# One ScalarE eviction for both orders of a matrix power, and the last passes in the order out, out, w1, w2, w1, w2

**Profile.** One profiled execution on the slowest core, in us unless ns is written; L12 is line 12 of the kernel. 1 busy time (PEld: TensorE's weight loads), 2 busy tenths in 40 slices (PEclk: granted clock), 3 DMA queues, 4 the chain that ended last, 5 costly groups with the idle time before them and its releaser, 6 DMA issues.

```text
span 2816.8 us, 39596 instructions; the slowest of 8 cores (2807.1 to 2816.8 us)
## 1 busy us (share of the span) xinstructions
PE 2254.1 (80%) x12370; PEld 1205.0 (43%) x12370; DVE 1301.4 (46%) x3457; ACT 888.3 (32%) x2104; POOL 474.6 (17%) x784
## 2 busy tenths in 40 slices
PE   2177777777777777788988565999999677999996
PEld 1144545454545454555333122444444223444442
DVE  3146676666676767675777845121000342211003
ACT  1145454545454545453444324111000023110000
POOL 1113222322222222222000000111111001111110
PEclk7577686758585858597899567999999888999998
DMA  8943535353535353535333044799899866999995
GB/s 208 172 79 56 80 48 82 48 76 48 80 50 80 50 80 49 82 56 84 63 61 59 21 103 84 129 153 153 147 152 150 204 110 100 153 152 149 150 150 126
DMA packets 126806, 287.05 MB, mean 102 GB/s; under 512 B 11504, under 2 KB 59888, under 8 KB 126608
## 3 DMA queue, kind: packets, MB, share of 16 engines
q0 software_dynamic: 63504, 230.91, 51.0%
q1 hardware_dynamic: 63104, 53.61, 9.3%
HBM read 498.43 MB, written 16.92 MB: 183 GB/s over the span
## 4 chain that ended last, share of the span: by engine, by line
PE 64%; DVE 19%; issue 7%; ACT 5%; DMA 4%; DVEq 0%; POOL 0%; SPq 0%; ACTq 0%; POOLq 0%
PE ps_f L1424 35%; PE ps_f L717 9%; PE ps_i L856 5%; PE ps_j L865 3%; DMA wb<-w_ada 3%; PE ps_j L862 2%; DVE chr L1206 2%; DVE chp L1204 2%; DVE oo L1151 2%; DMA x<-xT 2%; PE ps_s L818 2%; DVE sab L1137 1%; PE ps_s L817 1%; PE ps_k L1403 1%; DVE sa L1138 1%
## 5 line engine op out<-in xcount | busy, mean ns | idle before, releaser
L717 PE MATMUL ps_f<-hT,wb 128*128 128x512 bf16 x1792 | 478.4, 407 | 0.8 <-DVE modT L1289 0.8
L1424 PE MATMUL ps_f<-h,wb 128*128 128x512 bf16 x2048 | 446.3, 381 | 31.2 <-ACT h L1464 31.2
L1424 PE MATMUL ps_f<-rt,wb 128*128 128x512 bf16 x2048 | 446.9, 379 | 3.4 <-DVE rt L1501 3.4
L1424 PEld LDWEIGHTS ps_f<-h,wb 128*128 128x128 bf16 x2048 | 201.2, 98 | 276.3 <-issue 37.4
L1424 PEld LDWEIGHTS ps_f<-rt,wb 128*128 128x128 bf16 x2048 | 200.3, 98 | 245.5 <-issue 4.3
L1394 POOL DMA_DIRECT2D wb<-w x256 | 135.1, 528 | 850.3 <-PE ps_f L1424 838.6
L920 ACT ACTIVATE chq<-ps_i 128x256 fp32r<-128x256 f32 x320 | 122.4, 383 | 456.8 <-PE ps_i L856 456.8
L1501 DVE TENSOR_TENSOR rt<-rl 128x512 bf16<-128x512 f32 x128 | 88.7, 693 | 362.7 <-ACT rl L1470 362.7
L717 PEld LDWEIGHTS ps_f<-hT,wb 128*128 128x128 bf16 x1792 | 165.2, 104 | 166.3 <-issue 37.4
L856 PE MATMUL ps_i<-chq,chp 128*128 128x128 f32 x512 | 141.6, 368 | 108.5 <-DVE chr L1206 55.1
L1505 DVE COPY ft<-ps_f 128x512 f32<-128x512 f32 x32 | 22.1, 692 | 428.2 <-PE ps_f L1424 428.2
(11 more groups left out here) (271 smaller groups left out, 3497.4 us busy)
## 6 DMA issues: line engine op xcount, KB each, us to landing
wb<-w POOLq DMA_DIRECT2D x256, 512.0 KB, 6.8
wb<-w_ada POOLq DMA_DIRECT2D x96, 512.0 KB, 9.0
wb<-w_in POOLq DMA_DIRECT2D x56, 512.0 KB, 6.6
bc<-scr_fm SPq DMA_DIRECT2D x128, 128.0 KB, 8.7
wb<-w_out POOLq DMA_DIRECT2D x32, 512.0 KB, 7.8
x<-xT SPq DMA_DIRECT2D x4, 2048.0 KB, 34.6
x<-xT SPq DMA_DIRECT2D x2, 4096.0 KB, 28.2
y<-ft SPq DMA_DIRECT2D x32, 256.0 KB, 2.4
```

The source lines that it names most:

```text
L717: ins = e.matmul(PS[bank][:], wb(i)[:, kc, :], hT[:, kc, tk], start=kc == 0, stop=kc == 15)
L1424: ins = e.matmul(PS[BK[j]][:], wb(i)[:, kc, :], rhs, start=kc == 0 and kq == 0, stop=kc == 15 and (kind != 'w2' or kq == 3))
```

**Timings so far.**

- timed runs, us: 2890.0, 2822.63, 3071.22
- the profiled execution's own time, us: 2818.37
- its span on the slowest core, us: 2816.8
- spans of the eight cores, us: 2807.1 to 2816.8
- PE busy: 2254.1 us (80%)
- VectorE (DVE) busy: 1301.4 us (46%)
- ScalarE (ACT) busy: 888.3 us (32%)
- chain that ended last: PE 64%, DVE 19%, issue 7%, ACT 5%, DMA 4%

**Computes.**

```python
h = rmsnorm(x, pre1) * (1.0 + scale1) + shift1
mix, states = mixer(h, ...)          # gated DeltaNet (8 heads) and mLSTM (4 heads), both directions, then @ w_out
x = x + gate1 * rmsnorm(mix, post1)
h = rmsnorm(x, pre2) * (1.0 + scale2) + shift2
f = jnp.square(jax.nn.relu(h @ w1)) @ w2
x = x + gate2 * rmsnorm(f, post2)

# in gated_delta_chunked, for every chunk of 64 tokens:
a_mat = lower + jnp.eye(CHUNK)       # lower is strictly lower triangular
sol = lax.linalg.triangular_solve(a_mat, rhs, left_side=True, lower=True, unit_diagonal=True)
```

**Modification.** In the mixer, both orders of the next power go to bank i (256 columns each) and ScalarE evicts all 512 columns with one instruction into one buffer, CQP. Bank j holds Q·R alone, VectorE only adds it to R, and Q·R waits for the sum of the step before by its own counter.

In the last passes the order is out (half 0), out (half 1), w1 and w2 of half 0, w1 and w2 of half 1. The norms of half 0 run during out of half 1, those of half 1 during w1 of half 0, the h2 of half 1 is made during w2 of half 0, and the last norm of half 0 runs during w1 of half 1. X1 holds both halves; yT is reused for half of the squared activations, and w2 waits for them in four parts. The last norm of half 1 stays at the end.

```diff
+FPASS = [('out', 16, 0), ('out', 16, 1), ('w1', 64, 0), ('w2', 16, 0), ('w1', 64, 1), ('w2', 16, 1)]
...
-    CHQ = [sbs("chq%d" % i, [128, 2, 128], F32) for i in range(2)]
-    CHP = [sbs("chp%d" % i, [128, 2, 128], F32) for i in range(2)]
+    CQP = [sbs("cqp%d" % i, [128, 2, 2, 128], F32) for i in range(2)]
...
# pe_mix
                     else:
                         e.wait_ge(sem('i_ev'), 6 * m + k - 1)
-                        e.wait_ge(sem('j_ev'), 7 * m + k - 1)
-                        P, Q = CHP[(k - 1) % 2], CHQ[(k - 1) % 2]
...
+                        P, Q = CQP[(k - 1) % 2][:, 1], CQP[(k - 1) % 2][:, 0]
...
+                    for d in range(2):
+                        if k <= 4:
+                            ins = e.matmul(PS['i'][:, 256 + d * 128:384 + d * 128], Q[:, d, :].bitcast(F32R), P[:, d, :].bitcast(F32R),
+                                           start=True, stop=True)
                     if k <= 5:
                         ins.then_inc(sem('i_mm'), 1)
-                    for d in range(2):
-                        if k <= 4:
-                            ins = e.matmul(PS['j'][:, d * 128:d * 128 + 128], Q[:, d, :].bitcast(F32R), P[:, d, :].bitcast(F32R),
+                    if k >= 2:
+                        if k > 2 or m >= 1:
+                            e.wait_ge(sem('j_ev'), 6 * m + k - 2)
+                        for d in range(2):
+                            ins = e.matmul(PS['j'][:, d * 128:d * 128 + 128], Q[:, d, :].bitcast(F32R), R[:, d, :].bitcast(F32R),
                                            start=True, stop=True)
...
# act_mix
-                    e.activation(CHQ[k % 2][:].bitcast(F32R), PS['i'][:, 0:256].rearrange("p (d n) -> p d n", d=2), AF.Copy
+                    w = 2 if k <= 4 else 1
+                    e.activation(CQP[k % 2][:, 0:w].rearrange("p a d n -> p (a d n)").bitcast(F32R), PS['i'][:, 0:256 * w], AF.Copy
                                  )._wait_ge(sem('i_mm'), 6 * m + k).then_inc(sem('i_ev'), 1)
...
# dve_mix
-                    if k <= 4:
-                        ins = e.tensor_copy(CHP[k % 2][:].bitcast(F32R), ps[:, 0])
...
# pe_ffn
+        for c in range(16):
+            block('out', c, 1)
+            if c == 0:
+                e.wait_ge(sem('sq_o'), 16)
+                norm_part('k', 15)
+            if 2 <= c <= 9:
+                for q in (2 * c - 4, 2 * c - 3):
+                    e.wait_ge(sem('sq_x'), q + 1)
+                    norm_part('i', q)
+        for c in range(64):
+            if c == 0:
+                e.wait_ge(sem('h2'), 16)
+            block('w1', c, 0)
...
# dve_ffn
+        for c in range(16):
+            evac(MIX1[:, c, :], ('out', c, 1))
+            if c == 0:
+                e.wait_ge(sem('rvf'), 1)
+                e.wait_ge(sem('xres0'), 16)
+            if c < 8:
+                x1_part(2 * c, 0)
+                x1_part(2 * c + 1, 0)
+            if c == 11:
+                e.wait_ge(sem('rvf'), 2)
+            if c >= 11:
+                for q in range(3 * c - 33, 3 * c - 30):
+                    h2_part(q, 0)
+        h2_part(15, 0)
```

More of the change, by code:

```diff
@@ L118, in weight_order @@
                     w.append((('ada', ADA1 + 8 * it + j), at))
[L119 to L122, removed]
+    for kind, cnt, hf in FPASS:
+        w += [((kind, c, hf), (10 ** 6, 0)) for c in range(64 if kind == 'w2' else cnt)]
     return w
@@ L204, in close_scope @@
             g.__exit__(None, None, None)
-    CF = sb("cf", [128, NCF], F32)
     PR = sb("prmt", [128, NPRM], F32)
@@ L219, in build @@
     scopes.append([])
+    CF = sbs("cf", [128, NCF], F32)
     hT = sbs("hT", [128, KC, NT], BF16)
@@ L326, in build @@
     scopes.append([])
-    X1 = sbs("x1", [128, KC, NH], F32)
-    RT = sbs("rt", [128, 64, NH], BF16)
+    X1 = sbs("x1", [128, KC, NT], F32)
+    H2 = sbs("h2", [128, KC, NH], BF16)
     RV = sbs("rv", [128, NH], F32)
@@ L331, in build, with RT @@
     RL = [sbs("rl%d" % i, [128, NH], F32) for i in range(2)]
+    FT = sbs("ft", [128, KC, NH], F32)
     scopes.append([])
-    MIX = sbs("mix", [128, KC, NH], F32)
+    MIX1 = sbs("mix1", [128, KC, NH], F32)
     close_scope()
-    scopes.append([])
-    H2 = sbs("h2", [128, KC, NH], BF16)
+    RTB = sbs("rtb", [128, 32, NH], BF16)
     close_scope()
-    FT = sbs("ft", [128, KC, NH], F32)
-    close_scope()
+    MIX = [FT, MIX1]
+    def RT(c):
+        return yT[:, c // 2, c % 2 * 512:c % 2 * 512 + 512] if c < 32 else RTB[:, c - 32, :]
     PS = {n: nc.alloc_psum_tensor("ps_" + n, [128, 512], F32)
@@ L675, in pool_mix @@
                     if n >= 2:
-                        e.wait_ge(sem('j_ev'), 7 * (n - 2) + 3)
+                        e.wait_ge(sem('j_ev'), 6 * (n - 2) + 1)
                     e.wait_ge(sem('kq_sb'), n + 1)
@@ L803, in pe_mix @@
                     if ci == 0:
-                        e.wait_ge(sem('j_ev'), 7 * m + 7)
+                        e.wait_ge(sem('j_ev'), 6 * m + 6)
                     for d in range(2):
@@ L846, in pe_mix @@
                             e.wait_ge(sem('i_ev'), 6 * m)
-                            e.wait_ge(sem('j_ev'), 7 * m)
-                        P, Q, R = MLR[p][:, 0], MLR[p][:, 1], MLR[p][:, 2]
+                        P, Q = MLR[p][:, 0], MLR[p][:, 1]
                     else:
                         e.wait_ge(sem('i_ev'), 6 * m + k - 1)
-                        e.wait_ge(sem('j_ev'), 7 * m + k - 1)
-                        P, Q = CHP[(k - 1) % 2], CHQ[(k - 1) % 2]
-                        R = MLR[p][:, 2] if k == 2 else CHR[(k - 1) % 2]
+                        P, Q = CQP[(k - 1) % 2][:, 1], CQP[(k - 1) % 2][:, 0]
+                    R = MLR[p][:, 2] if k == 2 else CHR[(k - 1) % 2][:]
                     for d in range(2):
@@ L857, in pe_mix @@
                                            start=True, stop=True)
+                    for d in range(2):
+                        if k <= 4:
+                            ins = e.matmul(PS['i'][:, 256 + d * 128:384 + d * 128], Q[:, d, :].bitcast(F32R), P[:, d, :].bitcast(F32R),
+                                           start=True, stop=True)
                     if k <= 5:
                         ins.then_inc(sem('i_mm'), 1)
-                    for d in range(2):
-                        if k <= 4:
-                            ins = e.matmul(PS['j'][:, d * 128:d * 128 + 128], Q[:, d, :].bitcast(F32R), P[:, d, :].bitcast(F32R),
+                    if k >= 2:
[3 more added lines that the diff above has]
+                            ins = e.matmul(PS['j'][:, d * 128:d * 128 + 128], Q[:, d, :].bitcast(F32R), R[:, d, :].bitcast(F32R),
                                            start=True, stop=True)
[L864 to L867, removed]
+                        ins.then_inc(sem('j_mm'), 1)
                 if 0 <= m < NA and k == 7:
@@ L871, in pe_mix @@
                     e.wait_ge(sem('i_ev'), 6 * m + 5)
-                    e.wait_ge(sem('j_ev'), 7 * m + 6)
+                    e.wait_ge(sem('j_ev'), 6 * m + 5)
                     for d in range(2):
@@ L1199, in dve_mix @@
                 if 0 <= m < NA and k <= 6:
-                    e.wait_ge(sem('j_mm'), 7 * m + k)
-                    ps = PS['j'][:].rearrange("p (a d n) -> p a d n", a=2, d=2)
-                    R = MLR[m % 2][:, 2] if k == 2 else CHR[(k - 1) % 2][:]
-                    if k <= 4:
-                        ins = e.tensor_copy(CHP[k % 2][:].bitcast(F32R), ps[:, 0])
[L1205 to L1209, removed]
+                    if k >= 2:
+                        e.wait_ge(sem('j_mm'), 6 * m + k - 1)
+                        ps = PS['j'][:, 0:256].rearrange("p (d n) -> p d n", d=2)
+                        R = MLR[m % 2][:, 2] if k == 2 else CHR[(k - 1) % 2][:]
+                        dst = CHR[k % 2][:].bitcast(F32R) if k <= 5 else TTB[:]
+                        e.tensor_tensor(dst, R, ps, ALU.add).then_inc(sem('j_ev'), 1)
                 if 0 <= m < NA and k == 7:
@@ L1214, in dve_mix @@
                     e.tensor_copy(WT[m % 2][:], PS['j'][:, 0:256].rearrange("p (d n) -> p d n", d=2)
-                                  )._wait_ge(sem('j_mm'), 7 * m + 7).then_inc(sem('j_ev'), 1)
+                                  )._wait_ge(sem('j_mm'), 6 * m + 6).then_inc(sem('j_ev'), 1)
                 if 0 <= n < NA:
@@ L1357, in build @@
     BK = ['f0', 'f1', 'f2']
-    FF0 = WI[('out', 0, 0)]
     GRP = {}
     gcount = [0, 0, 0]
[L1361 to L1366, removed]
+    for kind, cnt, hf in FPASS:
+        for c in range(cnt):
+            j = len(GRP) % 3
+            GRP[(kind, c, hf)] = (j, gcount[j])
+            gcount[j] += 1
     def last_block(g):
@@ L1370, in last_block, with half @@
         return WI[(kind, 4 * c + 3 if kind == 'w2' else c, hf)]
+    def half(hf):
+        return slice(hf * NH, hf * NH + NH)
     def sp_ffn(e):
@@ L1377, in sp_ffn @@
         for hf in range(2):
-            tk = slice(hf * NH, hf * NH + NH)
```

(216 more changed lines are left out.)

**Predicted.** The prediction took the slots as bound by a loop through TensorE, an eviction and back, and the last passes by TensorE, which stops for norms. 2820 - 50 - 99 gives 2671; it predicted 2672 us, range 2610 to 2735.

**After the run.** Change in run time: -5.8%.

After the change the median of four runs is 2654.62 us (2647.59 to 2684.7), against 2857.52 us before (2822.63 to 3071.22, four runs). The ratio is 0.9421 with a 95% interval of 0.9293 to 0.955: faster. In some executions the cores of one die or of both show a lower granted clock than the others and the time is longer; the ratios here leave such executions out, while a median can hold them.

The account below looks back on a forecast made before the run.

Parts of the forecast that it names:

- 50 us in the mixer: DeltaNet slots: one 512-column ScalarE eviction replaces the ScalarE and VectorE pair; 50 us saved over the whole stage.
- 99 us in the last passes: Last passes: norms move inside the other half's pass, so TensorE's stops go; about 99 us saved, final norm stays.
- The three stops: Last passes: TensorE stops for norms in stretches of 43, 31 and 42 us; the 116 us go, with exceptions.
- 11 us for norm products: Last passes: about 11 us of the 116 us remain, as norm products that move into the passes.
- 6 us for a rest at the first w1 pass: First w1 pass: some 6 us of the 116 us remain, since it still waits for the last pieces of h2.
- The feared rival: Passes and slots: starved TensorE and a ScalarE bottleneck give back everything, about 2820 us; chances same 0.04, slower 0.01.
- The other half of that rival: DeltaNet slots: ScalarE becomes the new bottleneck, helping give back everything; chances same 0.04, slower 0.01.
- the first two waits: Slots: TensorE's waits at the next product ending on chr and chp, 50.3 and 17.1 us; about two thirds saved.
- the third: Slots: the state product's wait for oo, 87.8 us; a little of it should go because VectorE is freer.

**Why the prediction was right, and where it was small.**

The forecast was 2672 us in a range of 2610 to 2735, from a sum of 50 us in the mixer and 99 us in the last passes. The change measured 2654.62 us in the median; its two quickest runs are 173 us below the kernel before, where the sum had 149. The main cause is that TensorE no longer stops for three groups of norms in the last passes: with that part alone the kernel took 2722.61 instead of 2820.49 us, 98 us less. The other part, one ScalarE eviction in the mixer, gave 75 us alone (2745.85 us), and the two add up to the 173 us.

**The last passes (99 us forecast, 98 measured) went as reasoned.** The three stops took 43, 31 and 42 us, 116 together. From that I took 11 us for norm products that move into the passes and 6 us for a rest at the first w1 pass. In the trace after, TensorE is busy for 900.3 of the 903 us of the four long passes, and what is left of the stops is one wait of 4.9 us for h2. When one stop was put back, with both norms of the second half gathered in it and the order of the passes kept, the kernel took 2678.5 us against the 2648 us of the change's two quickest runs, and the passes grew by 32 us around a 37 us stretch. After the short stop that is left, TensorE runs at its lower clock for a while, as the timeline of core 5 shows (start us, us, what, and the wait before), and two windows behind the wait (stretch, busy us of PE, PEld, DVE, ACT, POOL, granted clock, DMA share, GB/s):

```profile
1712.45 9.77 PE L1415 MATMUL ps_f<-h,wb 128*128 128x512 bf16 x32 [4.89 <-ACT h L1489]
```

```profile
1712.45:1717.00 4.55, 4.55 (x11) 1.58 (x12) 0.00 (x0) 0.00 (x0) 0.00 (x0) 0.50 0.12 24
1722.20:1740.00 17.80, 17.80 (x85) 8.02 (x83) 3.46 (x5) 5.57 (x10) 2.64 (x5) 1.00 0.85 142
```

Right behind the wait the granted clock is 0.50, from 1722 us on it is 1.00. The 32 products take 9.77 us, where 16 at the full clock take 3.45, so 6.9 for 32. A wait of 5 us thus costs nearly 8, where the forecast had 6. The Trainium skill, page "TensorE: Matmul & The Clock Gate", section "What's actually happening", says that the slow state is the default and that activity releases it; these rows agree.

**The feared rival did not come.** A weight stream without pauses, with the x loads and the output stores on top, could have starved TensorE. The chain of what ended last after the change does name weight loads of 15 and 17 us. But the chain follows a load back over its whole flight (start us, us, what; core 2):

```profile
1634.43 14.99 DMA wb<-w_out
...
1653.71 17.02 DMA wb<-w_out
```

TensorE's own waits for weight blocks on the same core, from 1585 us to the end, sum to 4.6 us (total us, times, longest):

```profile
PE ps_f L1415 <- ACT h L1489: 4.9, 1, 4.9
PE ps_f L1415 <- DMA wb<-w: 2.5, 6, 0.6
PE ps_f L1415 <- DMA wb<-w_out: 2.1, 3, 0.9
```

The other half of that rival, ScalarE as the slots' new bottleneck, came in part: TensorE's wait for ScalarE's eviction more than doubled (25.4 to 57.3 us), but the slots became shorter all the same.

**The mixer (50 us forecast, 72 of slots and 75 of time measured) was under-sized.** The term of the sum was "about two thirds of the first two waits plus a little of the third". The first two are the waits of the power product that ended on VectorE, 67 us in 1000 us of slots; the third is the state product's wait for oo, a copy on VectorE beside the state updates, 87.8 us. As waits this came out about as reckoned: the first two went, while the wait for ScalarE's eviction rose from 25.4 to 57.3 us, so their net is about 35 us, and the third fell a little, to 83.7 us (in a stretch of slots 3% shorter). What the sum held at nothing is a change in TensorE's own busy time, and there 26 us went on core 5, as the windows below show.

What caused the gain is for the greater part the work taken from VectorE. With 109 us of useless copies put back in front of the sums, and nobody waiting for them, the kernel took 2700 us and the slots lost 51 of the 72 us; with 124 us of useless adds behind the sums, so that no sum came later, it took 2687 us and the slots lost 35. Making the power product wait for the sum again (2656.76 us) cost the slots only 10 us. With the adds, TensorE's waits for the state updates that stand behind them on VectorE grew (oo and vn together from 94.5 to 113.4 us between 300 and 1240 us). With the copies, the smaller part of the loss is waits; how VectorE's work comes to lengthen TensorE's products is not shown. These experiments overlap, and I do not split the last 10 to 20 us further.

Nor does the gain show in one wait. These are the windows of core 5 in the slots, before and then after (stretch, busy us of PE, PEld, DVE, ACT, POOL, granted clock, DMA share, GB/s):

```profile
300.00:1240.00 940.00, 739.87 (x4637) 496.47 (x4637) 624.93 (x1811) 447.84 (x1226) 240.25 (x359) 0.71 0.39 65
```

```profile
300.00:1240.00 940.00, 768.35 (x5063) 525.14 (x5061) 599.28 (x1721) 523.57 (x1307) 244.48 (x386) 0.74 0.45 69
```

TensorE idled 200.1 of the 940 us before the change and 171.7 after, and its granted clock was 0.71 before and 0.74 after. Over the whole of the slots of core 5 the windows are these: before, after, with the copies put back, and with the adds put behind (columns as above):

```profile
218.80:1327.60 1108.80, 874.59 (x5574) 587.09 (x5573) 732.58 (x2135) 526.49 (x1420) 281.59 (x421) 0.72 0.41 66
222.20:1260.70 1038.50, 848.49 (x5573) 579.72 (x5572) 656.01 (x1882) 575.73 (x1420) 268.69 (x421) 0.73 0.46 71
222.90:1312.30 1089.40, 881.55 (x5573) 588.91 (x5572) 731.46 (x2135) 576.26 (x1420) 272.95 (x421) 0.72 0.41 67
224.90:1297.30 1072.40, 858.69 (x5573) 580.43 (x5572) 746.56 (x2134) 576.41 (x1420) 281.65 (x421) 0.73 0.47 68
```

TensorE's idle time is 234, 190, 208 and 214 us in these four, and its busy time, for the same products, 875, 848, 882 and 859 us. Some 44 of this core's 70 us are idle time, and 26 are the same work done in less time. Of the 51 us that the copies cost, 18 are idle time and 33 are longer products. The projection products, which hardly wait for anyone, show it best (busy us, mean ns | idle before), after the change and with the copies put back:

```profile
L720 PE MATMUL ps_f<-hT,wb 128*128 128x512 bf16 x1057 | 284.8, 399 | 1.0 <-DMA wb<-w_in 1.0
L720 PE MATMUL ps_f<-hT,wb 128*128 128x512 bf16 x1057 | 300.0, 416 | 0.0
```

What moved the clock stays open: it does not simply follow the idle time, since the copies, with less idle time than the adds (208 against 214 us), had the lower clock (0.72 against 0.73) and the longer products.

The Trainium skill, page "TensorEngine Tiling (Array Packing)", section "PSUM Bottleneck", advises using both ScalarE and VectorE to empty PSUM. Here both did so before and after the change, and the gain came from the division between them: in the slots before the change VectorE was busy for 624.9 of 940 us and ScalarE for 447.8, and giving the second order to ScalarE made ScalarE's instruction longer (0.59 instead of 0.38 us) but removed one of 0.42 us from the fuller engine.

**What to carry to other kernels.**

Price work on an engine by its own time as well as by the waits that end on it: on VectorE, copies of 109 us that nobody waited for cost 51 us of slots, and adds of 124 us cost 35. Consider putting evictions on the engine that is less busy in that stage, even if its instruction gets longer; here it paid. Where one tensor engine runs passes over independent halves, order the passes so that each half's norm has the other half's pass to hide in; the stop then comes back almost whole, less the products that stay.

**What was not expected.**

Delaying a sum into the loop again cost little (10 us over 64 slots, with 0.4 us as the longest wait), though the loop counted step by step came out as long as before: the sum is mostly ready in time, probably because the projection work fills TensorE behind the products of each step. And a third of core 5's gain in the slots (26 of 70 us) was not fewer waits but the same products in less time, at a higher granted clock (0.71 to 0.74 between 300 and 1240 us).
